# Two float32 products of the mLSTM part as one product each over stacked high and low halves

### What is the reference?

```python
def step(carry, inp):                      # inside mlstm_chunked
    C, n, m = carry
    qc, kc, vc, ic, Fc = inp
    ...
    Dm = jnp.where(mask, Ft[..., :, None] - Ft[..., None, :] + it[..., None, :], -jnp.inf)
    b = Ft + m[..., None]
    mt = jnp.maximum(b, jnp.max(Dm, axis=-1))
    w_inter = jnp.exp(b - mt)
    P = jnp.exp(Dm - mt[..., None]) * jnp.einsum('bthd,bshd->bhts', qc, kc)
    ...
    m_new = mt[..., -1]
    dec = jnp.exp(b[..., -1] - m_new)
    ws = jnp.exp(Dm[..., -1, :] - m_new[..., None])
    C_new = dec[..., None, None] * C + jnp.einsum('bhs,bshv,bshk->bhvk', ws, vc, kc)
    n_new = dec[..., None] * n + jnp.einsum('bhs,bshk->bhk', ws, kc)
```

### What was edited?

`kwb` and the values become stacks of three blocks of 32 rows each, in fp32r. The values are high, low, high; the keys are high, high, low. So one product over 96 rows gives high times high, low times high and high times low. The blocks get their high and low parts by a copy into fp32r and a subtraction, and four small transfers between partitions put them into their rows; a copy makes `v3` out of the stack. The gate row becomes a stack of eight rows (high, low), with a transfer for the low half, and `sel` has a second set of ones. `kwb` is now built after `qbm`. Some semaphores take over the work of others that fall away.

```diff
@@ -176,6 +176,8 @@
 
         rows = [at(f"row{i}", [4, 553], w0 + i * RB) for i in range(9)]
         rowf, lf, ra, rl0, ri0, rm, rF, rmm, rr = rows
+        rlow = at("rlow", [4, T], w0, F32R)
+        rraw = at("rraw", [2 * H, T], w0 + RB, F32R)
         rowi = at("rowi", [4, T], w0 + 9 * RB)
         big = at("big", [P, T], w0 + 10 * RB)
         ss = at("ss", [P, 2, NB, P], w0)
@@ -183,7 +185,14 @@
         qb = at("qb", [P, 2, NB, 2, TS], w0 + 12288)
         rt = [at(f"rt{i}", [P, PADM], w0 + 12288 + (i + 4) % 6 * 2304) for i in range(6)]
         cts = at("cts", [P, NB, P + 1], og0)
-        kwb = at("kwb", [TS, NB, P], og0 + 4128)
+
+
+        kwb = at("kwb", [3 * TS, NB, P], og0 + 4128, F32R)
+        vraw = at("vraw", [3 * TS, H, P], og0 + 8224, F32R)
+        k3 = at("k3", [3 * TS, H, P], og0 + 10272, F32R)
+        v3 = at("v3", [3 * TS, H, P], early + 4128, F32R)
+        vlow = at("vlow", [TS, H, P], og0 + 12320, F32R)
+        klow = at("klow", [TS, H, P], og0 + 14368, F32R)
 
         m0_ = w0 + 12 * TB
         junk = at("junk", [P, D_MODEL], m0_)
@@ -199,24 +208,25 @@
         negm = at("negm", [P, P], o)
         cau = at("cau", [P, P], o + 512)
         negs = at("negs", [TS, TS], o + 1024)
-        blk = at("blk", [2 * TS, NB], o + 1280)
+        blk = at("blk", [3 * TS, NB], o + 1280)
         blkc = at("blkc", [P, NB, TS], o + 1312)
-        sel = at("sel", [4, H, P], o + 2336)
+        sel = at("sel", [2 * H, H, P], o + 2336, F32R)
         wa2 = at("wa2", [RANK, 2 * P], o + 4384)
         wq = at("wq", [P, 3, H, P], o + 5408)
         bd = at("bd", [P, 2, 4, P], o + 11552)
         ch = at("ch", [P, NB, P], o + 11552)
         cols = at("cols", [P, 5, 100], o + 15648)
         ecol = at("ecol", [P, 5, 68], o + 17664)
-        rowb = at("rowb", [4, T], o + 19040)
+
+        rowb = at("rowb", [2 * H, T], o + 19040, F32R)
         ga = at("ga", [RANK, T], o + 21216)
         sg = at("sg", [P, T], o + 21216)
         sml = at("sml", [P, 208], o + 23392)
         ns = at("ns", [P, 2, 4, 27], o + 21216)
         rhn = at("rhn", [P, 4, 9], o + 24224)
         caus = at("caus", [2 * TS, 2 * TS], o + 24384)
-        blk2 = at("blk2", [2 * TS, 2 * NB], o + 24640)
-        o += 24704
+        blk2 = at("blk2", [3 * TS, 3 * NB], o + 24640)
+        o += 24736
         assert BASE + o <= 229368, (BASE + o, 229368)
         ch_buf = [ch, at("ch1", [P, NB, P], w0 - RXB), at("ch2", [P, NB, P], w0 - RXB + 4096)]
         dec = sml[:, 0:32]
@@ -523,17 +533,19 @@
                 pick(view, ALU.is_ge, fill, 0, [[-LS, nb], [0, LS]], 1).then_inc(s("masks"), 1)
 
             then(pool.memset(blk2[:], 1.0))
-            then(pick(blk2[:], ALU.is_ge, 0.0, 0, [[-LS, 2 * NB]], 1))
-            then(pick(blk2[:], ALU.is_ge, 0.0, LS - 1, [[LS, 2 * NB]], -1))
-            pool.tensor_tensor(blk[:], blk2[:, 0:NB], blk2[:, NB:2 * NB], ALU.add).then_inc(s("masks"), 1)
+            then(pick(blk2[:], ALU.is_ge, 0.0, 0, [[-LS, 3 * NB]], 1))
+            then(pick(blk2[:], ALU.is_ge, 0.0, LS - 1, [[LS, 3 * NB]], -1))
+            then(pool.tensor_tensor(blk[:], blk2[:, 0:NB], blk2[:, NB:2 * NB], ALU.add))
+            pool.tensor_tensor(blk[:], blk[:], blk2[:, 2 * NB:3 * NB], ALU.add).then_inc(s("masks"), 1)
 
             lo(1, 1, KT_IN)
             then(pool.memset(blkc[:], 0.0))
             pick(blkc[:].rearrange("p a (b t) -> p a b t", t=LS), ALU.not_equal, 1.0, 0,
                  [[1, NB], [-1, NB], [0, LS]], 0).then_inc(s("masks"), 1)
 
-            then(pool.memset(sel[:], 0.0))
-            pick(sel[:], ALU.not_equal, 1.0, 0, [[-1, H], [0, P]], 1).then_inc(s("masks"), 1)
+            then(pool.memset(sel[:].bitcast(F32), 0.0))
+            then(pick(sel[:], ALU.not_equal, 1.0, 0, [[-1, H], [0, P]], 1))
+            pick(sel[:], ALU.not_equal, 1.0, -H, [[-1, H], [0, P]], 1).then_inc(s("masks"), 1)
 
             def lo_units(u0, u1):
 
@@ -681,7 +693,7 @@
                     tr(bank(4)[:, c * 100:(c + 1) * 100], big[0:100, mcols(c)], 100)
                 tr(bank(5)[0:TS, 0:100], big[0:100, SEQ:T], 100)
                 for h in range(H):
-                    ins = mm(bank(5)[:, P + 12 * h:P + 12 * h + 12], sel[:, h, :], rr[:, 0:12], start=True, stop=True)
+                    ins = mm(bank(5)[:, P + 12 * h:P + 12 * h + 12], sel[0:4, h, :].bitcast(F32), rr[:, 0:12], start=True, stop=True)
                 ins.then_inc(s("rows_tr"), 1)
 
             def v_gA(c):
@@ -820,6 +832,7 @@
                 n = MCH if c < NMC else TS
                 cs = mcols(c)
                 if c == 0:
+                    pe.wait_ge(s("cols"), 1)
                     pe.wait_ge(s("mq"), H)
                     pe.wait_ge(s("mk"), H)
                 else:
@@ -896,7 +909,7 @@
                 mm(bank(7)[0:TS, 0:129], pt[0:TS, h, 0:TS], vt[0:TS, h, :], start=True, stop=True)
                 mm(bank(7)[:, 256:256 + NB], kw[0:TS, h, :], blk[0:TS], start=True, stop=True)
                 for g in range(2):
-                    ins = mm(bank(4 + g), vt[0:TS, h, 0:P], kwb[:, 4 * g:4 * g + 4, :], start=True, stop=True)
+                    ins = mm(bank(4 + g), v3[:, h, :], kwb[:, 4 * g:4 * g + 4, :], start=True, stop=True)
                 ins.then_inc(s("sI"), 1)
 
             def v_mout(_):
@@ -1185,7 +1198,7 @@
             def v_decays(_):
 
                 act.wait_ge(s("bc"), 3)
-                func(dec, dec, ACT.Exp, scale=1.0 / 16).then_inc(s("dec"), 1)
+                func(dec, dec, ACT.Exp, scale=1.0 / 16).then_inc(s("decays"), 1)
                 func(g1[:], bc[:], ACT.Exp, scale=1.0 / 16).then_inc(s("decays"), 1)
                 func(kd[:], bc[:], ACT.Exp, scale=-1.0 / 16).then_inc(s("decays"), 1)
 
@@ -1201,6 +1214,7 @@
 
             def v_rowst(_):
                 act.wait_ge(s("rows"), 1)
+                act.dma_start(rraw[4:8].bitcast(F32), rlow[:].bitcast(F32)).then_inc(s("stack_in"), 16)
                 store(io["p_mlstm_m"].rearrange("l b h -> h (l b)"), rm[:, SEQ:SEQ + 1])
                 store(io["s_mlstm_m"].rearrange("l b h -> h (l b)"), rm[:, SEQ + 5:SEQ + 5 * NB + 1:5])
 
@@ -1325,6 +1339,11 @@
                 for h in range(H):
                     ins = func(kw[0:n, h, :], bank(4)[0:n, h * P:(h + 1) * P], ACT.Copy, scale=ecol[0:n, c, 64 + h:65 + h])
                 ins.then_inc(s("kw"), 1)
+                if c == NMC:
+                    act.wait_ge(s("stack"), 1)
+                    for dst, src in ((vraw[TS:2 * TS], vlow[:]), (vraw[2 * TS:3 * TS], vraw[0:TS]), (k3[TS:2 * TS], k3[0:TS]),
+                                     (k3[2 * TS:3 * TS], klow[:])):
+                        act.dma_start(dst.bitcast(F32), src.bitcast(F32)).then_inc(s("stack_in"), 16)
 
             def rms_of(c, n):
                 act.wait_ge(s("msum"), c + 1)
@@ -1498,7 +1517,7 @@
 
             hi(U_DOWN + 2)
             hi(U_DOWN + 3)
-            act.wait_ge(s("fnt"), 1)
+            act.wait_ge(s("fst"), 2)
             for a in range(4):
                 q = fnt[32 * a:32 * a + 2 + 2 * NB]
                 store(io["p_ffn_conv"][0, 0].rearrange("w (f a i) -> a w f i", a=4, i=32)[a], q[0:2])
@@ -1687,18 +1706,23 @@
                 v.tensor_copy(rmm[:, 0:SEQ], rm[:, 1:1 + SEQ])
                 then(v.tensor_copy(tokens(rmm)[1], m0[2][:, :, 1:]))
 
-                then(v.tensor_tensor(rowb[:], rF[:, 0:T], rmm[:, 0:T], ALU.subtract))
+                rb = ra[:, 0:T]
+                then(v.tensor_tensor(rb, rF[:, 0:T], rmm[:, 0:T], ALU.subtract))
+                then(v.tensor_copy(rraw[0:4], rb))
+                v.tensor_tensor(rlow[:], rb, rraw[0:4].bitcast(F32), ALU.subtract)
                 then(v.tensor_tensor(big[0:4], rowi[:], rF[:, 0:T], ALU.subtract))
                 before = (rm[:, 0:SEQ:MCH], rm[:, 1 + SEQ:1 + SEQ + 5 * NB:5])
-                last = (rowb[:, MCH - 1:SEQ:MCH], rowb[:, SEQ + LS - 1:T:LS])
+                last = (rb[:, MCH - 1:SEQ:MCH], rb[:, SEQ + LS - 1:T:LS])
                 for q, n in ((0, MCH), (1, LS)):
-                    v.tensor_tensor(tokens(big[32:36])[q], tokens(rowb)[q], each(before[q], n), ALU.add)
+                    v.tensor_tensor(tokens(big[32:36])[q], tokens(rb)[q], each(before[q], n), ALU.add)
                     v.tensor_tensor(tokens(big[96:100])[q], tokens(big[0:4])[q], each(last[q], n), ALU.add)
                 v.tensor_scalar(big[64:68], rmm[:, 0:T], -1.0, None, ALU.mult)
                 v.tensor_tensor(rr[:, 0:NMC], last[0], before[0], ALU.add)
                 v.tensor_tensor(rr[:, NMC:NMC + NB], last[1], before[1], ALU.add).then_inc(s("rows"), 1)
 
             def v_rowt(_):
+                dve.wait_ge(s("stack_in"), 16)
+                v.tensor_copy(rowb[:], rraw[:].bitcast(F32))
                 dve.wait_ge(s("rows_tr"), 1)
                 v.tensor_copy(cols[:, 0:4, :], bank(4)[:, 0:400].rearrange("p (c x) -> p c x", c=4))
                 v.tensor_copy(cols[0:TS, 4, :], bank(5)[0:TS, 0:100]).then_inc(s("cols"), 1)
@@ -1706,13 +1730,13 @@
```

(26 more changed lines are left out.)

### Where does the old version spend its time?

How to read it: one execution, slowest core, us unless ns; L and a number is a source line. 1 busy time by engine, 2 the same in 40 slices (tenths; PEclk the granted TensorE clock), 3 DMA queues, 4 the chain that set the end, 5 groups by cost and what they waited for, 6 DMA issues and landing times.

```text
span 998.5 us, 19261 instructions
## 1 busy us (share of the span) xinstructions
PE 975.5 (98%) x7568; PEld 951.0 (95%) x7568; DVE 577.8 (58%) x896; ACT 410.1 (41%) x588; POOL 259.8 (26%) x145
## 2 busy tenths in 40 slices
PE   9999999998989999999999999999999999999995
PEld 8999999898979999888999999999999999999995
DVE  5585335269854357766545677776777777313132
ACT  6642333468654655223332344444444444212121
POOL 2543222242412223132432420010000000233330
PEclk9999999999999999999999999999999999999998
DMA  5336222243223222435223422233222233532222
GB/s 148 84 86 143 80 70 75 55 117 109 64 65 86 64 64 75 127 84 175 74 74 57 106 84 85 85 94 94 84 84 84 84 89 95 131 89 85 82 58 89
DMA packets 171816, 89.31 MB, mean 89 GB/s; under 512 B 13594, under 2 KB 169888, under 8 KB 171767
## 3 DMA queue, kind: packets, MB, share of 16 engines
q1 hardware_dynamic: 154341, 79.16, 28.7%
q10 hardware_dynamic: 17426, 9.47, 3.6%
HBM read 82.29 MB, written 6.32 MB: 89 GB/s over the span
## 4 chain that ended last, share of the span: by engine, by line
PE 86%; DVE 8%; ACT 3%; issue 2%; ACTq 0%; POOL 0%; DVEq 0%; POOLq 0%
PE ps L585 74%; PE ps L574 3%; PE ps L603 1%; PE ps L814 1%; PE ps L895 1%; PE ps L899 1%; PE ps L644 1%; DVE rt L1857 1%; PE ps L833 1%; PE ps L610 0%; PE ps L829 0%; DVE bc L1631 0%; DVE gv L1825 0%; ACT whi L1070 0%; PE ps L840 0%
## 5 line engine op out<-in xcount | busy, mean ns | idle before, releaser
L509 POOL TENSOR_TENSOR wlo<-stage,whi 128x1024 fp32r<-128x1024 f32 (+2 forms) x77 | 230.4, 2992 | 480.1 <-ACT whi L1070 368.4
L585 PE MATMUL ps<-xh,whi 128*128 128x272 f32 x1536 | 322.6, 291 | 0.6 <-ACT mo L1166 0.6
L585 PE MATMUL ps<-xh,wlo 128*128 128x272 f32 x1536 | 318.3, 289 | 0.0
L585 PE MATMUL ps<-xl,whi 128*128 128x272 f32 x1536 | 317.7, 288 | 0.0
L585 PEld LDWEIGHTS ps<-xh,whi 128*128 128x128 f32 x1536 | 242.3, 189 | 4.4 <-issue 1.3
L585 PEld LDWEIGHTS ps<-xl,whi 128*128 128x128 f32 x1536 | 242.1, 189 | 0.0
L585 PEld LDWEIGHTS ps<-xh,wlo 128*128 128x128 f32 x1536 | 240.6, 189 | 0.0
L1070 ACT ACTIVATE whi<-stage 128x1024 fp32r<-128x1024 f32 (+2 forms) x59 | 72.5, 1230 | 171.7 <-PE ps L585 160.2
L1079 ACT ACTIVATE whi<-stage 128x1024 fp32r<-128x1024 f32 (+1 forms) x54 | 59.9, 1110 | 142.8 <-PE ps L585 142.8
L558 POOL COPY up<-fst 128x16 f32 (+1 forms) x44 | 23.6, 538 | 231.3 <-DVE ca L2095 228.4
L2095 DVE SCALAR_TENSOR_TENSOR ca<-up,par,ca 128x560 f32<-128x560 f32 x88 | 70.3, 799 | 6.1 <-DVE ca L2095 3.2
(11 more groups left out here) (415 smaller groups left out, 1345.0 us busy)
## 6 DMA issues: line engine op xcount, KB each, us to landing
stage<-w_in SPq DMA_DIRECT2D x52, 512.0 KB, 3.8
stage<-w_up SPq DMA_DIRECT2D x44, 512.0 KB, 3.7
stage<-w_down SPq DMA_DIRECT2D x16, 704.0 KB, 4.6
stage<-w_branch SPq DMA_DIRECT2D x24, 256.0 KB, 4.1
stage<-w_out SPq DMA_DIRECT2D x8, 512.0 KB, 3.9
ch<-state_mlstm_C ACTq DMA_DIRECT2D x4, 512.0 KB, 4.2
s_mlstm_C<-ch ACTq DMA_DIRECT2D x4, 512.0 KB, 3.3
xp<-x_prompt SPq DMA_DIRECT2D x1, 2048.0 KB, 9.4
```

The lines of the kernel that those rows point to most:

```text
L509: pool.tensor_tensor(wlo[:, slot, 0:kt], stage[:, slot, 0:kt], whi[:, slot, 0:kt].bitcast(F32), ALU.subtract).then_inc(s("lo"), 1)
L585: ins = mm(dst[:, r, :], w[:, slot, k0 + k, :], x(k)[:, r * HT:(r + 1) * HT], start=first and k == 0 and q == 0, stop=last and k == n - 1 ...
```

### What were the times without the change?

| what | before |
|---|---|
| median time, us | 1000.32 (998.41 to 1003.79) |
| time of the profiled execution, us | 1000.22 |
| its span, us | 998.5 |
| matrix engine (PE) busy | 975.5 us, 98% |
| its weight loads (PEld) busy | 951.0 us, 95% |
| VectorE (DVE) busy | 577.8 us, 58% |
| ScalarE (ACT) busy | 410.1 us, 41% |
| GpSimd (POOL) busy | 259.8 us, 26% |
| mean granted clock of the matrix engine | 0.991 |
| chain that ended last: PE, DVE, ACT | 86%, 8%, 3% |

### Did it help?

The kernel needs nearly the same time, 0.23% less.

The changed kernel takes 997.44 us (median of 20 runs, 995.74 to 1001.84) against 1000.47 us for the kernel before (20 runs, 996.89 to 1003.79). The ratio is 0.9977, with a 95% interval of 0.9966 to 0.9988: 2.3 us less, between 1.2 and 3.4 us.

What follows compares the result with a forecast made beforehand. The matrix engine, busy 98% of the span, was taken to bound the kernel. Terms of 6.0 + 2.6 + 1.0 - 1.2 - 3.0 - 1.2 = 4.2 us saved gave 995.9 us, range 991 to 1000.5 us.

Steps and rivals of the forecast that it cites:

- the likelier class: Whole kernel: a time within 0.5% of the kernel before, chance 0.53, against 0.42 for faster and 0.05 for slower.
- The update's products: Sample update, per head: two instructions over stacked halves replace four half-rate ones, 1.5 us a head, 6.0 us saved over four.
- The broadcasts: Gate-row broadcast: four full-rate instructions a chunk replace eight, 0.65 us saved in each of four chunks, 2.6 us.
- The later signal: Gate rows: a copy and a subtraction ahead of the signal the matrix engine waits for, about 1.2 us added.
- The clock behind the updates: Behind the first head's update, clock at 0.59 for 4 us: a shorter quiet stretch may return 1 us.
- The wait at the first head: First head's sample update: stacked operands come near 402 instead of 399.17, so 3 us of waiting added.
- The later heads: Other three heads: mask product now behind the query product, about 0.4 us of wait in each, 1.2 us added.

### Why was the prediction right in direction and range, and where its steps missed?

The prediction said 995.9 us, 4.2 us less in its sum, with a range of 991 to 1000.5 us. (From 1000.32 us its sum gives 996.1 us, not 995.9.) The kernel before takes 1000.47 us and the changed one 997.44 us; by the ratio of the runs, 0.9977 (0.9966 to 0.9988), the gain is 2.3 us. The direction and the range held, the likelier class (within 0.5%) too, and the saving was put 1.9 us too high. The range was wide, and the sum came as near as it did partly because steps that missed offset one another.

**Main cause of the measured outcome.** The gain comes from the sample update, as far as the runs can tell. With the update alone changed, the kernel took 0.9969 (0.9956 to 0.9982) of the time before, 3.1 us less. With the gate row alone changed it took 1.0000 (0.9982 to 1.0019). In the profile of the changed kernel the four heads of the update gain 4.9 us: the products are 5.3 us shorter, a slow clock worth 3.6 us is gone, and new waits take back some 3.6 us (that makes 5.3 us, so 0.4 us is left open). A slow clock behind the last head then costs 2.5 us. The gate row's shorter broadcasts return 2.0 us, and what VectorE has to do for them ahead of a signal that the matrix engine waits for takes that back. The kernel before with nothing but a copy and a subtraction of those sizes put ahead of that signal took 1.0056 (1.0034 to 1.0077), 5.6 us more; with the two operations moved behind the signal, the changed kernel took 0.9947 (0.9926 to 0.9968). The size of this cost is known only roughly. By the gate row alone it is about 2 us, by moving the operations away about 3 us, by adding them 5.6 us, each give or take some 2 us.

**The update's products: nearly right.** The prediction took four instructions at 1.96 us a head to become two at 0.45 us, 6.0 us over four heads. From the start of these products to the start of the next it was 1.89 us (401.64 to 403.53) and is 0.56 us (403.25 to 403.81), 1.33 us a head, 5.3 us in all. The Trainium skill, page "FP8 and Floating Point Precision", section "TensorE Precision Notes", says that a true FP32 product takes four passes through the array and that reduced precision reads the number truncated. The trace goes along with that in time: two float32 products of 512 columns took 1.89 us and two of fp32r 0.56 us, with the clock at 1.00 in both, 3.4 times as long. In the profile a float32 product is two instructions and not four; how the passes fall on them is not shown.

**The broadcasts: mis-sized a little.** Predicted were 0.65 us in each of four prompt chunks, 2.6 us. The changed kernel was 3.2 us behind the old one ahead of them and 1.2 us after, so they returned 2.0 us, 0.49 us each: four instructions over 8 rows take 0.66 us where eight over 4 rows took 1.15 us.

**The later signal: the step that failed.** The prediction priced the copy and the subtraction ahead of the row signal at 1.2 us, the wait alone. The wait did grow from 1.23 to 2.32 us. But behind it the matrix engine's clock stayed at its lower level of 1.2 GHz for longer: over 84 to 96 us the granted clock was 0.72 in the profile of the changed kernel and 0.86 in that of before, with the engine busy all through the stretch that followed. That cost another 1.5 us by 96 us. Over all runs the mean granted clock goes the same way, compared within a series. It was 0.9904 in the kernel before and 0.9852 with a copy and a subtraction added to it whose results nobody uses; about 0.001 is 1 us, so most of the 5.6 us of this pair is clock and not wait. On another chip it was 0.9901 in the kernel before, 0.9887 with the gate row alone and 0.9886 in the changed kernel with one gating moved, which have the later signal, and 0.9919 with the update alone and 0.9915 with the two operations moved behind the signal, which don't. So the later signal lowers the clock. Where in the span it does so is not settled. In the eight profiles the clock over 84 to 96 us is 0.86, 1.00 and 0.72 without the later signal (the kernel before, the update alone, the two operations moved behind the signal) and 0.86 once (the gate row alone) and 0.72 four times with it. And in the profile of the kernel before with the two operations added, 3.3 us more are lost between 97 and 311 us, in slow stretches that the profile with the two operations moved shows too. The Trainium skill, page "TensorE: Matmul & The Clock Gate", section "What's actually happening", says that the gate passes half or all of the pulses by how busy the array has been, and that its measuring does not restart with the kernel, so that the point of the change varies. The trace agrees: the levels seen are 0.50 and 1.00, and the same kernel's runs had mean clocks from 0.985 to 0.993. For this reason one profile is a poor witness here.

**The clock behind the updates: right that it returns, wrong in size, and wrong that nothing else is lost.** The prediction gave 1 us for it. In the profile before, 400 to 420 us and 420 to 440 us had a clock of 0.91 each, a loss of 1.8 us each; in the changed kernel both are at 1.00. Of the four other profiles with the new update, two have 1.00 in both and two (the update alone, and the changed kernel with the first gating moved one step later) still have 0.91 in the first. But the changed kernel's profile has a slow stretch at 452 to 458 us that the profile before has not (0.66 against 1.00 over 450 to 460 us), and the running account of the starts loses 2.5 us there. All four other profiles with the new update have 0.83 over 450 to 460 us; of the three with the old one, two have 1.00 (the kernel before, the gate row alone) and one 0.83 (the kernel before with the later signal). What sets this stretch off was not tried. That 3.6 us returned less 2.5 us lost comes out near the predicted 1 us is luck.

**The wait at the first head: nearly right in sum, wrong in place.** Predicted was 3 us of waiting for the stacked operands, because the stacking, four transfers and a copy come between. The operands were there at 400.60 us, and the matrix engine waited only 0.41 us for them; it had come 1.2 us later to that point than before. The transfers were not the trouble. The rest turned up one visit later: 1.99 us of waiting at the next head's state transposes, 2.4 us in all. The reason is VectorE's order. In both orders tried, what VectorE did behind the mask product took 3.2 us longer beside GpSimd's subtraction. In the changed kernel the first head's output gating, three operations, stood there ahead of the state update: its first operation took 3.93 us instead of 0.73 us and ended 0.56 us after the subtraction. With each gating put behind its head's update the wait for the state fell to 0.21 us, the waits of the stage from 6.3 to 4.8 us, and the time to 0.9962 (0.9947 to 0.9977) of before. The hold did not go: the first half of the update then took 4.46 instead of 1.22 us. What went from the path is the time that the three operations take by themselves (0.73, 0.43 and 0.69 us, 1.85 us). With two gatings in one place the wait only moved: 0.21 us here, 2.70 us at the second head's operands, and 0.9992 (0.9978 to 1.0005). The Trainium skill, page "SBUF — State Buffer", section "SBUF: two separate sides", describes a port pair that VectorE and GpSimd share as an exclusive lock for a whole instruction. These rows agree with that for the gating, which ends only after GpSimd has. They don't for the mask product, which also has two operands in SBUF and began 0.1 us later than GpSimd's operation, and was not held; the records of GpSimd's starts are rough, and this was not looked into.

**The later heads: about right.** Predicted were 1.2 us for three heads. The matrix engine waited 0.9 us for the operands of the second and third head and not at all at the fourth, though the fourth mask product was held for 4.52 us there.

### What carries over to other kernels?

When a change makes work of the bounding engine cheaper by giving another engine something to prepare, look first for the signal that the preparation stands ahead of. Two VectorE operations of about 1.2 us in all, ahead of a signal that the matrix engine was already waiting for, cost 5.6 us (3.4 to 7.7) when added to the old kernel, and moving them behind it in the new one brought some 3 us. And a VectorE operation next to a GpSimd operation can cost several times its length (3.93 instead of 0.73 us here). Moving that operation doesn't remove the hold, which falls on the next one (4.46 instead of 1.22 us). So put what nobody waits for behind what somebody waits for, and read the visit after it as well, because a held operation shows up as a wait one step later.

### What did the runs show of the hardware that was not expected?

- Lengthening a wait of the matrix engine from 1.2 to 2.4 us cost 5.6 us (3.4 to 7.7) of a kernel of 1000 us, mostly through a lower mean clock (0.9852 against 0.9904). In the profile of that kernel the engine was busy from 88 to 96 us and passed 10 or 11 instructions in 2 us up to 94 us, then 18.
- The place of the slow stretches changes from one profile to the next, also where the work in front of them is the same: behind the row transposes (84 to 96 us) the clock was 0.86, 1.00 and 0.72 in the profiles of the kernel before, the one with the update alone and the changed kernel with the two operations moved behind the signal, whose matrix engine waits 1.2 us there in all three.
- Four small transfers between partitions, behind one another on one queue, were issued in 0.61 to 0.64 us each, and the operation that needed the last of them started at 399.03 us, 1.5 us after the last issue ended (396.93 us plus 0.61 us).
